# DeltaNet's two pairs of heads planned as two lanes, and weights laid out by blocks

### What is the reference?

```python
qkv = silu(causal_depthwise_conv(concat([dn_q, dn_k, dn_v]), dn_conv_w[l]))
cq, ck, cv = l2norm(heads(q)), l2norm(heads(k)), heads(v)        # 4 heads of 128, 2048 tokens
g_log = -exp(dn_a_log) * softplus(dn_a + dn_dt_bias);  beta = sigmoid(dn_b)
# gated_delta_rule, in chunks of 64 tokens, n = 32 chunks:
gc = cumsum(g, axis=-1)
decay = exp(where(tril, gc[:, None] - gc[None, :], -inf))
lower = where(strict, (k * beta) @ k.T * decay, 0)
t_inv = solve(eye + lower, eye)                                   # 64 x 64 for each chunk
u = t_inv @ (v * beta);   w = t_inv @ (k * beta * exp(gc))
a_intra = where(tril, q @ k.T * decay, 0)
def step(state, chunk):                                           # 32 in sequence
    v_new = u - w @ state
    o = (q * exp(gc)) @ state + a_intra @ v_new
    state = state * exp(gc[-1]) + (k * exp(gc[-1] - gc)).T @ v_new
o_dn = rmsnorm(o, dn_norm_g) * silu(dn_z)
```

### Which lines change?

- `chunk_part` is started twice, once for each pair of heads, and each has its own `rk, gj, rb, bg, ed, dd, Pm, PTm, Tt, kbg, vb`. The tiles `gb`, `gb2` and `egcb` stay single; a counter `front` lets a lane begin a group only when the other has passed them.
- The exponentials of the running decay and the scaled queries move to a lane of their own, `eg_lane`. The request for three free banks at the start of a group is gone; kq comes ahead of kk, and the transposed mask product behind both. `LT` is no longer a tile.
- The gate `silu(z)` is written into the output tile `obT`, so `z_lane` no longer waits for a buffer.
- The estimated clocks change: ScalarE and VectorE instructions count 0.09 and 0.07 us less for their own engine, results of TensorE are taken to be seen 0.24 instead of 0.15 us later, and several TensorE estimates of the attention, memory and retention lanes shrink. These feed the order of every stage.
- All weights lie in DRAM by blocks of 128 columns, in the order (block, partition, row group, column), so that a tile of 1,024 by 128 is one run of 4 KB for each partition. The eight columns of the decay and beta projections are an input of their own.

```diff
+BLOCKS = {"w_in": (8, 128, [*range(0, C_DNA, 128), *range(C_RTQ, IN_COLS, 128)]), "w_ab": (8, 8, [C_DNA]),
+          "w_mem_kv": (8, 128, range(0, 512, 128)), "w_rts": (8, 128, range(0, 512, 128)), "w_out": (8, 128, range(0, D, 128)),
+          "w_br_sb": (4, 128, range(0, D, 128)), "w_br_dn": (4, 128, range(0, D, 128)), "w_br_ret": (4, 128, range(0, D, 128)),
+          "w_br_mem": (2, 128, range(0, D, 128))}
...
-        self.clk[eng] = s + us
+        self.clk[eng] = s + us - {"act": 0.09, "dve": 0.07}.get(eng, 0.0)
         if out:
-            self.at[out] = s + us + (0.15 if eng == "pe" else 0.06)
+            self.at[out] = s + us + (0.24 if eng == "pe" else 0.07)
...
-                 scratch={}, out_free={}, hist={}, S=None, q_conv=[], q_z=[], cps=[], taps=[], ks=[], norms=[])
-        weave(P, [scan_part(D), chunk_part(D), norm_lane(D), ksq_lane(D), silu_lane(D), cp_lane(D), tap_lane(D), z_lane(D), mm_lane(D), fill_ev_lane(D), fill_lane(D)])
+                 scratch={}, out_free={}, hist={}, S=None, q_conv=[], q_z=[], eg=[], fp={}, front=0, cps=[], taps=[], ks=[], norms=[])
+        weave(P, [scan_part(D), chunk_part(D, 0), chunk_part(D, 1), eg_lane(D), norm_lane(D), ksq_lane(D), silu_lane(D), cp_lane(D), tap_lane(D), z_lane(D), mm_lane(D), fill_ev_lane(D), fill_lane(D)])
...
-            for g in range(2):
-                hs = (2 * g, 2 * g + 1)
...
-                yield ("dve", [e1p], 3)
-                P.unit("c_gb", **kw)
-                A["gb"] = dv()
-                P.est("dve", 0.69, [e1p], A["gb"])
-                yield ("pe", [A["gb"]], 3)
-                P.unit("c_gm", **kw)
-                A["gcb"], A["e0"], A["e1"] = product(), product(), product()
-                P.est("pe", 1.25, [A["gb"], A["gcb"]["free"]], A["gcb"]["mm"])
-                P.est("pe", 1.0, [A["e0"]["free"]], A["e0"]["mm"])
-                P.est("pe", 1.0, [A["e1"]["free"]], A["e1"]["mm"])
-                A["q_in"] = [D["q"][bt, h] for h in hs]
-                yield ("act", [A["e0"]["mm"], V["qg"][1] if V else None], 0, "exp")
-                A["eg0"], A["eg1"] = read(A["e0"]), read(A["e1"])
-                P.unit("c_eg", **kw)
...
+            while not all((bt, h) in D["q"] for h in hs) or (bt >= 2 and bt - 2 not in D["out_free"]) or D["front"]:
+                yield lambda: all((bt, h) in D["q"] for h in hs) and (bt < 2 or bt - 2 in D["out_free"]) and not D["front"]
+            A = dict(l=l, bt=bt, g=g, hs=hs, par=bt % 2, prev=V, fp=D["fp"], out_free=D["out_free"].get(bt - 2, []))
+            D["fp"], D["front"] = A, 2
+            kw = dict(A=A)
+            A["q_in"] = [D["q"][bt, h] for h in hs]
+            A["out_wait"] = A["out_free"]
+            e1p = A["fp"]["e1"]["mm"] if A["fp"] else None
+            yield ("dve", [e1p], 0)
+            P.unit("c_gb", **kw)
+            A["gb"] = dv()
+            P.est("dve", 0.69, [e1p], A["gb"])
+            yield ("pe", [A["gb"]], 1)
+            A["gcb"] = product()
+            P.unit("c_gm", **kw)
+            P.est("pe", 0.85, [A["gb"], A["gcb"]["free"]], A["gcb"]["mm"])
+            D["eg"].append(A)
+            while not all((bt, h) in D["lk"] for h in hs):
+                yield lambda: all((bt, h) in D["lk"] for h in hs)
...
+            yield ("pe", [*A["k_in"]], 2)
+            A["kq"], A["kk"] = product(), product()
+            P.unit("c_kk", **kw)
+            P.est("pe", 0.45, [*A["k_in"], A["kq"]["free"]], A["kq"]["mm"])
+            P.est("pe", 0.45, [A["kk"]["free"]], A["kk"]["mm"])
+            yield ("dve", [A["kq"]["mm"], A["dd"]], 0)
+            A["aT"] = read(A["kq"])
+            P.unit("c_at", **kw)
+            P.est("dve", 0.69, [A["kq"]["mm"], A["dd"]], A["aT"])
+            yield ("dve", [A["kk"]["mm"], A["aT"]], 0)
+            A["LT"] = read(A["kk"])
+            P.unit("c_lt", **kw)
+            P.est("dve", 0.69, [A["kk"]["mm"], A["aT"]], A["LT"])
+            yield ("pe", [A["gb2"]], 1)
+            A["nb"] = product()
+            P.unit("c_nb", **kw)
+            P.est("pe", 0.53, [A["gb2"], A["nb"]["free"]], A["nb"]["mm"])
+            D["front"] -= 1
+            yield ("dve", [A["nb"]["mm"], A["LT"]], 0)
+            A["Pm"] = read(A["nb"])
...
+            while "qg" not in A:
+                yield lambda: "qg" in A
+            D["out"][bt, g] = V = A
+            for h in hs:
+                D["qkv_free"][bt, h] = [A["qg"][1], A["qsq"], A["kq"]["mm"], A["kp"]["mm"], A["vp"]["mm"], A["gj"]]
+
+    def eg_lane(D):
+        for n in range(8):
+            while len(D["eg"]) <= n:
+                yield lambda: len(D["eg"]) > n
+            A = D["eg"][n]
+            F = A["fp"]
+            A["eg"] = []
+            for s in range(2):
+                e = "e" + "01"[s]
+                yield ("pe", [A["gb"]], 1)
+                A[e] = product()
+                P.unit("c_ge", A=A, s=s)
+                P.est("pe", 0.53, [A[e]["free"]], A[e]["mm"])
+                yield ("act", [A[e]["mm"], F["qg"][1] if F else None], 0, "exp")
+                A["eg"].append(read(A[e]))
+                P.unit("c_eg", A=A, s=s)
+                P.est("act", 0.59, [A[e]["mm"]], A["eg"][s], "exp")
+            yield ("pool", [A["eg"][1], *A["out_free"]], 0)
+            A["qg"] = [po(), po()]
+            P.unit("c_qg", A=A)
+            P.est("pool", 2.5, [A["eg"][0]], A["qg"][1])
+            D["front"] -= 1
+            yield ("act", [*A["q_in"], *A["out_free"]], 0)
+            A["qsq"] = ac()
+            P.unit("c_qs", A=A)
+            P.est("act", 1.06, [*A["q_in"], *A["out_free"]], A["qsq"])
 
...
-            P.est("pe", 0.1 + 0.25 * W + (0.26 if k["j"] >= 0 else 0), [free, *qk], u["z"])
+            P.est("pe", 0.1 + 0.22 * W + (0.2 if k["j"] >= 0 else 0), [free, *qk], u["z"])
...
-    wsrc = {"w_in": din("w_in", [DEPTH, D, IN_COLS]), "w_mem_kv": din("w_mem_kv", [DEPTH, D, 512]),
-            "w_br_sb": din("w_br_sb", [DEPTH, 512, D]), "w_br_dn": din("w_br_dn", [DEPTH, 512, D]),
-            "w_br_ret": din("w_br_ret", [DEPTH, 512, D]), "w_br_mem": din("w_br_mem", [DEPTH, 256, D]),
-            "w_out": din("w_out", [DEPTH, D, D]), "w_rts": din("w_rts", [DEPTH, D, 512])}
+    wsrc = {n: din(n, [DEPTH, len(cols), 128, rows, w]) for n, (rows, w, cols) in BLOCKS.items()}
...
-            zsT = [sb(f"dzs{i}", [128, 4, TC], BF16, ph) for i in range(2)]
...
-            rk, gj, rb, bg, ed = [sb("d" + n, [128, 2, 4], F32, ph) for n in ("rk", "gj", "rb", "bg", "ed")]
+            rk, gj, rb, bg, ed = [[sb(f"d{n}{i}", [128, 2, 4], F32, ph) for i in range(2)] for n in ("rk", "gj", "rb", "bg", "ed")]
             gb = sb("dgb", [128, 8, 64], F32, ph)
             gb2 = sb("dgb2", [128, 8, 64], F32, ph)
-            dd = sb("ddd", [128, 8, 64], F32, ph)
-            LT = sb("dLT", [128, 8, 64], F32, ph)
+            dd = [sb(f"ddd{i}", [128, 8, 64], F32, ph) for i in range(2)]
             egcb = [sb(f"degcb{i}", [128, 8, 64], F32, ph) for i in range(2)]
-            Pm = sb("dPm", [128, 8, 64], BF16, ph)
-            PTm = sb("dPTm", [128, 8, 64], BF16, ph)
-            Tt = [sb(f"dTt{i}", [128, 8, 64], BF16, ph) for i in range(2)]
-            kbg = sb("dkbg", [128, 8, 128], BF16, ph)
-            vb = sb("dvb", [128, 8, 128], BF16, ph)
+            Pm = [sb(f"dPm{i}", [128, 8, 64], BF16, ph) for i in range(2)]
+            PTm = [sb(f"dPTm{i}", [128, 8, 64], BF16, ph) for i in range(2)]
+            Tt = [[sb(f"dTt{i}{j}", [128, 8, 64], BF16, ph) for j in range(2)] for i in range(2)]
+            kbg = [sb(f"dkbg{i}", [128, 8, 128], BF16, ph) for i in range(2)]
+            vb = [sb(f"dvb{i}", [128, 8, 128], BF16, ph) for i in range(2)]
...
-                pool.dma_start(out=wbp[w["slot"]][:, 0:w["rows"], 0:n], in_=wsrc[nm][l, :, c0:c0 + n].rearrange("(k p) n -> p k n", p=128)
-                               ).then_inc(SE(f"w_ld{w['slot']}"), 16)
+                pool.dma_start(out=wbp[w["slot"]][:, 0:w["rows"], 0:n], in_=wsrc[nm][l, list(BLOCKS[nm][2]).index(c0), :, :, :]).then_inc(SE(f"w_ld{w['slot']}"), 16)
...
-    for n in ["w_in", "w_mem_kv", "w_br_sb", "w_br_dn", "w_br_ret", "w_br_mem", "w_out"]:
-        m[n] = np.ascontiguousarray(inputs[n], dtype=f)
+    for n, (rows, cols_w, cols) in BLOCKS.items():
+        src = m["w_rts"] if n == "w_rts" else np.asarray(inputs["w_in" if n == "w_ab" else n], dtype=f)
+        m[n] = np.ascontiguousarray(np.stack([src[:, :, c:c + cols_w].reshape(DEPTH, rows, 128, cols_w).transpose(0, 2, 1, 3) for c in cols], axis=1))
```

More of the change, by code:

```diff
@@ L350, in deltanet @@
         ring["banks"] = (0, 1, 2, 3, 4)
-        w = P.weight(("w_in", l, C_DNA, 8), n=8)
+        w = P.weight(("w_ab", l, C_DNA, 8), n=8)
         u = P.unit("dn_gates", l=l, w=w, ws=[w], ld=("dn_ld", P.t("dn_ld", 32)), p=product(), p2=None)
@@ L436, in z_lane @@
             bt, h, xi, u = D["q_z"][0]
-            while bt >= 2 and (bt - 2, 3) not in D["zr"]:
-                yield lambda: (bt - 2, 3) in D["zr"]
```

(252 more changed lines are left out.)

56 lines of the change are left out of this document (26 added, 30 removed).

### Where does the old version spend its time?

One profiled execution on the slowest core, in us unless ns is written; L12 is line 12 of the kernel. 1 busy time (PEld: TensorE's weight loads), 2 busy tenths in 40 slices (PEclk: granted clock), 3 DMA queues, 4 the chain that ended last, 5 costly groups with the idle time before them and its releaser, 6 DMA issues.

```text
span 3097.3 us, 56481 instructions; the slowest of 8 cores (3074.0 to 3097.3 us)
## 1 busy us (share of the span) xinstructions
PE 2539.5 (82%) x18696; PEld 1240.5 (40%) x18960; DVE 1659.1 (54%) x2583; ACT 1710.5 (55%) x2561; POOL 619.1 (20%) x781
## 2 busy tenths in 40 slices
PE   2878797688889784999977788966987988759997
PEld 0334444444435341444433344444433444324443
DVE  3777723636554443555567775064465444445555
ACT  3755543268888885222355555333888888822223
POOL 1544421210010101111035443122000100012110
PEclk7987887589999896999989877956998998879999
DMA  5963563041022002665498543703211200056644
GB/s 136 106 66 36 52 101 84 2 67 18 11 28 23 15 10 59 85 87 72 104 159 81 56 50 40 158 2 57 23 16 17 26 13 15 13 95 91 72 71 163
DMA packets 391117, 184.39 MB, mean 60 GB/s; under 512 B 334016, under 2 KB 352704, under 8 KB 390848
## 3 DMA queue, kind: packets, MB, share of 16 engines
q0 software_dynamic: 327600, 82.50, 29.5%
q1 hardware_dynamic: 63248, 98.27, 10.1%
HBM read 220.22 MB, written 42.34 MB: 85 GB/s over the span
## 4 chain that ended last, share of the span: by engine, by line
PE 61%; issue 11%; DVE 10%; ACT 9%; DMA 5%; POOL 3%; DVEq 0%; POOLq 0%; ACTq 0%; another core or an unknown queue 0%; SPq 0%
PE ps L2534 19%; PE ps L2735 6%; PE ps L2544 6%; PE ps L2556 4%; PE ps L2577 4%; PE ps L2582 3%; PE ps L2744 3%; PE ps L2564 3%; PE ps L2591 2%; DVE s_dacc L2016 2%; PE ps L2350 2%; ACT s_wv L1878 2%; ACT s_pe L1899 1%; PE ps L2433 1%; DMA s_wb<-w_in 1%
## 5 line engine op out<-in xcount | busy, mean ns | idle before, releaser
L2534 PE MATMUL ps<-s_hT,s_wb 128*128 128x512 bf16 x2610 | 638.9, 383 | 16.2 <-POOLq L1568 9.3
L2534 PEld LDWEIGHTS ps<-s_hT,s_wb 128*128 128x128 bf16 x2688 | 255.8, 99 | 327.5 <-issue 44.8
L1646 POOL DMA_DIRECT2D s_wb<-w_in x254 | 226.7, 895 | 747.4 <-PE ps L2534 221.8
L1955 ACT ACTIVATE s_sg<-ps,s_bgh 128x512 f32<-128x512 f32 x192 | 131.9, 687 | 429.3 <-PE ps L2534 429.3
L2156 DVE TENSOR_TENSOR s_run<-s_run,s_spb 128x1024 bf16<-128x1024 bf16 (+3 forms) x288 | 173.8, 604 | 316.1 <-PE ps L2582 214.5
L1864 ACT ACTIVATE s_ez<-ps 128x1024 f32<-128x1024 f32 (+2 forms) x320 | 285.5, 892 | 97.8 <-PE ps L2568 53.0
L1878 ACT ACTIVATE s_wv<-ps 128x1024 bf16<-128x1024 f32 (+2 forms) x320 | 284.3, 895 | 58.0 <-PE ps L2582 52.9
L1871 ACT ACTIVATE s_spb<-s_ez 128x1024 bf16<-128x1024 f32 (+2 forms) x320 | 297.2, 929 | 5.7 <-DVE s_run L2156 0.7
L2016 DVE SCALAR_TENSOR_TENSOR s_dacc<-s_dxin,s_dncw,s_dacc 128x512 f32<-128x512 f32 x288 | 257.2, 904 | 59.1 <-ACT s_dacc L1774 47.1
L2350 PE MATMUL ps<-s_hT,s_wb 128*128 128x512 bf16 x992 | 247.9, 398 | 35.7 <-DMA s_wb<-w_in 22.2
L2544 PE MATMUL ps<-s_hT,s_wb 128*128 128x512 bf16 x984 | 247.7, 404 | 15.3 <-DVE s_dPTm L2093 7.3
(11 more groups left out here) (258 smaller groups left out, 3849.8 us busy)
## 6 DMA issues: line engine op xcount, KB each, us to landing
s_wb<-w_in POOLq DMA_DIRECT2D x252, 256.0 KB, 5.4
gs<-s_fst SPq DMA_DIRECT2D x64, 256.0 KB, 3.5
s_kg<-gs SPq DMA_DIRECT2D x64, 256.0 KB, 7.2
s_xt<-xT SPq DMA_DIRECT2D x4, 2048.0 KB, 10.7
s_oRT<-xT SPq DMA_DIRECT2D x4, 2048.0 KB, 10.1
zs<-s_fst SPq DMA_DIRECT2D x64, 128.0 KB, 2.7
s_fst<-zs SPq DMA_DIRECT2D x64, 128.0 KB, 2.3
s_wout<-w_out POOLq DMA_DIRECT2D x16, 256.0 KB, 9.4
```

The lines of the kernel that those rows point to most:

```text
L1646: pool.dma_start(out=wbp[w["slot"]][:, 0:w["rows"], 0:n], in_=wsrc[nm][l, :, c0:c0 + n].rearrange("(k p) n -> p k n", p=128)).then_inc(SE( ...
L2534: i = pe.matmul(ps[b][:, :], lhsT=wb(w)[:, k, :], rhs=hT[:, k, tsl(u)], start=(k == 0), stop=(k == 7))
```

### What were the times without the change?

| what | value |
|---|---|
| times, 3 runs | 3097.03, 3100.46, 3233.05 us; median 3100.46 us |
| profiled execution | 3099.18 us, span 3097.3 us |
| TensorE (PE) busy | 2539.5 us, 82% |
| VectorE (DVE) busy | 1659.1 us, 54% |
| ScalarE (ACT) busy | 1710.5 us, 55% |
| GpSimd (POOL) busy | 619.1 us, 20% |
| GpSimd's DMA queue | 327,600 packets, 82.50 MB, 29.5% of 16 engines |
| DeltaNet stage, layer 0 and layer 1 | about 75 to 630 us and 1580 to 2140 us |

### What was expected?

It saw no engine full all the time in the DeltaNet stages, with TensorE waiting for one eviction after another, and for weights. 3100 - 80 (lanes) - 40 (weight layout) = 2980 us, 8 times in 10 between 2900 and 3060.

### Did it help?

Faster: a run takes 6.4% less time than it did.

The changed kernel takes 2902.72 us at the median against 3102.16 us; the ratio is 0.936, 95% interval 0.9339 to 0.9381.

What follows compares the result with a forecast made beforehand.

Steps and rivals of the forecast that it cites:

- The total: Whole kernel: 2980 us, 8 times in 10 between 2900 and 3060; faster by over 2% 0.79.
- the DeltaNet term: Two DeltaNet stages: lanes for the pairs of heads save 40 us for a layer, 80 in all.
- A pair of lanes gains 25 us in the tail and 15 in the middle, by overlap.: DeltaNet stage: one pair's evictions beside the other's products save 25 us in the last 132, 15 in the 260 before.
- Should the projections still come in one block, the tail's gain stays.: DeltaNet: even if the 83 us of kept projections ahead of the tail stay together, its 25 us gain holds.
- The weights' layout saves 40 us of 62.6.: TensorE's weight waits, 22.2 us in DeltaNet's projections and 40.4 at the merge's starts: 4 KB runs save two thirds, 40 us.
- Zero for the reordered attention stages.: Attention stages: the new estimates reorder them too; the gain was taken as zero.

### Why was the prediction right in its size and wrong in its account?

**The main cause is one block in the order, which the overlap was not needed to remove.** In the kernel before, the planner put 47 of the 64 kept projections of each layer (projections for other branches and gates), 376 matmuls and 81 us, between the first steps of the sixth group of the DeltaNet chain and its exponential. VectorE waited 81.7 us in one piece (us in total, times, longest, from 410 to 502 us):

```profile
DVE s_dLT L2054 <- ACT s_ddd L1815: 81.7, 1, 81.7
```

Nothing of the chain moved, and what was left of the chain then ran alone, with TensorE at a granted clock of 0.58. With the planner's new estimates alone, on one chain and the old weights, the kernel took 0.952 of the time before (2958.04 to 2963.68 us), and each DeltaNet stage about 490 us instead of 560. That is 4.8 of the 6.4%. Lowering the planner's assumed time for a change of ScalarE's function table from 1.3 to 1.0 us, and nothing else, gave 0.9626: the longest run of kept projections fell from 376 matmuls to 73.

**The total** was forecast at 2980 us within 2900 to 3060, and came at 2902.72, 2.7 us inside the lower end. That the range held is owed to its width and not to the account. The step that failed is the DeltaNet term: 40 us for a layer was forecast and 88 and 92 were measured.

**"A pair of lanes gains 25 us in the tail and 15 in the middle, by overlap."** The overlap is worth less, and the rest of the change more. The changed kernel held to one group at a time took 2935.6 us, 33 us more than with two in flight, or 14.6 and 12.6 us for a DeltaNet stage against the 40 forecast. The new estimates alone, which break the block up, gave 62 and 76 us for a stage.

**"Should the projections still come in one block, the tail's gain stays."** The block was read as harmless, because TensorE is busy and at full clock in it. It was the largest cost on view: VectorE's 1.9 us in 83 is a chain that stands still, and TensorE's slow tail behind it is chain work that could have run beside the projections. The question that the prediction did not ask is what ended VectorE's idle time there. The waits answer it in one line, 81.7 us for one exponential.

**In the changed kernel the block still exists** (376 matmuls in 81 us again), but it comes after the chain. The chain with its scan ends at about 459 us instead of 630, and then the projections run alone. So the two remedies replace each other in part: with two lanes and the old estimates the kernel took 2895.67 to 2913.35 us, the same as with the new ones. Either removes the block from inside the chain. Whether the second lane does it by the overlap or by its finer requests stays open: no kernel was run with the old estimates, the finer requests and one group at a time. ScalarE waits for the stores of the projections in both places, 22.3 us from 410 to 502 us in the kernel before and 30.5 us from 457 to 570 us in the changed one, and TensorE's 376 matmuls take 81 us in both (us in total, times, longest):

```profile
ACT s_fst L1947 <- DMA gs<-s_fst: 22.3, 11, 4.1
...
ACT s_fst L1959 <- DMA gs<-s_fst: 30.5, 20, 3.1
```

**"The weights' layout saves 40 us of 62.6."** TensorE's waits for weights fell by 25 us. The layout alone gave a ratio of 0.9983, about 5 us; the old layout put back in the changed kernel cost 30 us (2932.93 and 2933.01 us). The 40 was too much: two thirds of the wait were counted, and it fell by four tenths. At the two starts of the merge 27.4 us are left of 40.4. Of the 30 us in the changed kernel about 15 lie at these starts (42.7 us of waits with the old layout, 27.4 with the new) and 8.1 and 6.8 us in the DeltaNet stages. Alone, the layout took 13.5 us off the same waits at the merge, and the kernel hardly moved; why it is worth more beside the lanes was not isolated.

The Trainium skill, DMA: Bandwidth & Descriptors, section "Why small descriptors are slow (HBM only)", says that each packet carries a fixed overhead. The trace agrees in direction: 82.50 MB took 29.5% of the DMA engines' time in 327,600 packets, and 18.3% in 52,656 with the layout alone changed (19.3% in the changed kernel).

**"Zero for the reordered attention stages."** With the new estimates instead of the old, the two-lane kernel's attention stages took 602.5 and 594.2 us instead of 609.3 and 613.2; about 26 us gained there, and 30 lost in the DeltaNet stages. Zero in sum was right for that kernel; the prediction named no effect of the estimates on the DeltaNet stages, and in the kernel before they alone made these two stages 138 us shorter.

The parts, worked out from ratios to the kernel before measured beside each (2933.0 / 3099.8 = 0.946 for lanes and estimates on the old layout): estimates 4.8%, lanes on top of it 0.6%, layout on top of both 1.0%. In another sequence they get other shares, since lanes and estimates both remove the block.

### What carries over to other kernels?

A stretch in which one engine is at 100% and full clock is not thereby well used: look at what the other engines wait for in it, and before adding up idle shares take each engine's longest single wait and ask whether the chain stands still in it. The length alone does not say: in the changed kernel VectorE waits 87.9 us in one piece at the end of the stage, with nothing of the chain left to do. Where a planner or a priority rule orders independent work beside a chain, bound how long the filler may hold the chain back. When two changes come together, run each alone: here a part that seemed a matter of bookkeeping, the estimates, reached three quarters of the gain by itself, and taken out of the whole change it cost nothing; another part that shortened its waits by a third moved the time by 0.2%.

### What did the runs show of the hardware that was not expected?

- A change of ScalarE's table cost 1.30 us in all: in the kernel before the eviction ahead of it ended at 498.57 + 0.69 = 499.26 us, the load ran from 499.27 for 1.28 us, the exponential began at 500.56. The Trainium skill, ScalarE: Activation LUTs, section "What ACT_TABLE_LOAD costs", gives about 1283 ns for the load and a further 1380 ns to drain. The load agrees; no drain is to be seen between these times, and the measurement decides.
- GpSimd is busy 550 ns in the mean (252 loads) to issue one load of 128 runs of 4 KB, against 895 ns (254 loads) for the same tile in 1,024 runs of 512 bytes: an eighth of the runs, six tenths of the time.
- VectorE's convolution steps, the same instruction 288 times, took 904 ns in the mean before, 893 with the layout alone, 901 with the estimates alone, 857 with lanes and estimates on the old layout and 838 with all. What slows them was not isolated.
